# Delta rule: the second heads' queries products in another bank, the mixing matrices later, the modulation steps spread

## What was changed

The queries product of the second head of each lane is written to bank 3 instead of bank 1. There it waits for the decay of the first head (which reads bank 3) and no longer for the first head's mixing matrices. The filling matmuls, which keep TensorE occupied, write bank 2 instead of 3. VectorE makes all four systems in a row, then for each lane the first head's mixing matrices and the first inverse, then the second heads' mixing matrices. The eight modulation steps of a round stand at 1, 1, 2, 2, 2 ahead of the levels, where they stood at 4, 1, 1, 1, 1. Nothing is added to or taken from the arithmetic.

```diff
-        LEVEL_STEPS = ((4, 1, 1, 1, 1), (4, 1, 1, 1, 1))
+        LEVEL_STEPS = ((1, 1, 2, 2, 2), (1, 1, 2, 2, 2))
...
+        def queries_bank(L, a):
+            return L.bank[1 + 2 * a]
...
                         if a:
-                            pe.wait_ge(d["mixed"], at_head(r, n, 0))
+                            pe.wait_ge(d["decay"], at_head(r, n, 0))
                         for i, (jt, it) in enumerate(pairs):
-                            mm = pe.matmul(L.bank[1][:, i * P:(i + 1) * P], kT[:, jt * P:(jt + 1) * P],
+                            mm = pe.matmul(queries_bank(L, a)[:, i * P:(i + 1) * P], kT[:, jt * P:(jt + 1) * P],
                                            qT[:, it * P:(it + 1) * P], start=True, stop=True)
                         mm.then_inc(d["queries"], 1)
-                pe.wait_ge(d["decay"], at_head(r, 0, 0))
-                fill(pe, lanes[0].bank[3], 5)
+                pe.wait_ge(d["decay"], at_head(r, 0, 1))
+                fill(pe, lanes[0].bank[2], 5)
...
                         if s == 1:
-                            pe.wait_ge(d["mixed"], at_head(r, n, 1))
+                            pe.wait_ge(d["mixed"], at_head(r, n, 0))
...
                 for n, L in enumerate(lanes):
+                    pe.wait_ge(d["mixed"], at_head(r, n, 1))
                     pe.wait_ge(d["u_near"], at_lane(r, n))
...
                 def mixed(n, a):
-                    L, kq = lanes[n], lanes[n].bank[1]
+                    L, kq = lanes[n], queries_bank(lanes[n], a)
...
-                for n in range(2):
-                    system(n, 0)
-                for n in range(2):
+                for n, a in ORDER:
+                    system(n, a)
+                for n, L in enumerate(lanes):
                     mixed(n, 0)
-                for n in range(2):
-                    system(n, 1)
-                for n, L in enumerate(lanes):
-                    mixed(n, 1)
                     dve.wait_ge(d["level"], masked_level(r, n, 0))
                     dve.tensor_tensor(L.Y, C("ident_half").rearrange("p (o i) -> p o i", o=1).broadcast_to([P, 8, HALF]),
                                       L.level[:, 0, :, :], ALU.subtract).then_inc(d["first"], 1)
+                for n in range(2):
+                    mixed(n, 1)
                 ada_steps(0)
```

## The computation

```python
decay = jnp.exp(jnp.where(incl, g[..., :, None] - g[..., None, :], -jnp.inf))
a_mat = jnp.where(strict, jnp.einsum('bhnid,bhnjd->bhnij', k_beta, k) * decay, 0.0)
a_mat = a_mat + jnp.eye(CHUNK, dtype=q.dtype)
rhs = jnp.concatenate([v * beta[..., None], k_beta * jnp.exp(g)[..., None]], axis=-1)
sol = lax.linalg.triangular_solve(a_mat, rhs, left_side=True, lower=True)
attn = jnp.einsum('bhnid,bhnjd->bhnij', q, k) * decay
...
v_new = u_c - jnp.einsum('bhcd,bhde->bhce', w_c, state)
o_c = (jnp.einsum('bhcd,bhde->bhce', q_c * jnp.exp(g_c)[..., None], state)
       + jnp.einsum('bhij,bhje->bhie', attn_c, v_new))
```

## Where the time went without the edit

| | |
|---|---|
| median of 3 runs | 1166.95 us (1165.76 to 1169.86) |
| the profiled execution | 1165.85 us, its span 1164.0 us |
| PE busy | 1095.0 us (94%) |
| DVE busy | 855.5 us (73%) |
| ACT busy | 549.7 us (47%) |
| POOL busy | 149.7 us (13%) |
| mean granted TensorE clock | 0.989 |
| granted clock, 802 to 826 us | 1.00 |
| granted clock, 850 to 856 us | 0.72 |
| granted clock, 863 to 866 us | 0.61 |

### One profiled run, no edit

The page is one execution under the profiler, slowest core; times in us unless marked ns, Lnnn a source line. Parts: engine busy times, 40 slices in busy tenths (PEclk is TensorE's granted clock), DMA queues, the critical chain, the costliest instruction groups (busy, mean ns, idle before and its releaser), DMA issues. The chain is left out here.

```text
span 1164.0 us, 19531 instructions
## 1 busy us (share of the span) xinstructions
PE 1095.0 (94%) x7462; PEld 917.3 (79%) x7462; DVE 855.5 (73%) x1435; ACT 549.7 (47%) x989; POOL 149.7 (13%) x108
## 2 busy tenths in 40 slices
PE   5899899899999999999999999998989999999997
PEld 5687588687777788878778887888889777888886
DVE  5866788798897899965489947858596666855554
ACT  1253475534665534444477755442241435545442
POOL 0020131122512000001000002006051220000020
PEclk9998899999999999999999999999989999999999
DMA  8875445478764699965465553941011355955561
GB/s 314 289 267 210 128 145 162 153 245 292 241 200 157 204 347 339 345 217 190 130 208 175 176 189 95 323 143 57 21 38 40 110 174 164 330 190 172 190 186 58
DMA packets 143389, 221.56 MB, mean 190 GB/s; under 512 B 10850, under 2 KB 66615, under 8 KB 143169
## 3 DMA queue, kind: packets, MB, share of 16 engines
q1 hardware_dynamic: 140532, 216.39, 56.5%
q10 hardware_dynamic: 2765, 3.93, 1.0%
HBM read 219.24 MB, written 1.05 MB: 189 GB/s over the span
## 5 line engine op out<-in xcount | busy, mean ns | idle before, releaser
L574 ACT CAST w_parts<-ring 128x1024 fp32r<-128x1024 f32 (+2 forms) x288 | 289.8, 1036 | 233.7 <-DMA ring<-in_w_ffn_up 72.2
L579 DVE TENSOR_TENSOR w_parts<-ring,w_parts 128x1024 fp32r<-128x1024 f32 (+2 forms) x276 | 338.7, 1265 | 83.1 <-ACT w_parts L574 76.8
L620 PE MATMUL bank<-w_parts,lhs_hi 128*128 128x512 f32 (+2 forms) x960 | 382.7, 399 | 10.4 <-issue 5.8
L622 PE MATMUL bank<-w_parts,lhs_lo 128*128 128x512 f32 (+2 forms) x960 | 373.9, 390 | 0.0
L635 PE MATMUL bank<-w_parts,lhs_hi 128*128 128x512 f32 (+2 forms) x960 | 259.9, 389 | 5.5 <-DVE w_parts L579 5.5
L620 PEld LDWEIGHTS bank<-w_parts,lhs_hi 128*128 128x128 f32 x960 | 182.3, 190 | 51.9 <-issue 11.2
L635 PEld LDWEIGHTS bank<-w_parts,lhs_hi 128*128 128x128 f32 x960 | 178.0, 188 | 42.5 <-DVE w_parts L579 8.8
L622 PEld LDWEIGHTS bank<-w_parts,lhs_lo 128*128 128x128 f32 x960 | 182.3, 190 | 32.3 <-issue 1.0
L768 DVE SCALAR_TENSOR_TENSOR ada_acc<-ring,c_act,ada_acc 128x512 f32<-128x512 f32 x203 | 165.3, 814 | 13.5 <-DMA ring<-in_ada_w 3.4
L620 PE MATMUL bank<-w_parts,up_hi 128*128 128x512 f32 x176 | 68.7, 390 | 0.0
L622 PE MATMUL bank<-w_parts,up_lo 128*128 128x512 f32 x176 | 68.5, 389 | 0.0
(11 more groups left out here) (365 smaller groups left out, 1352.0 us busy)
## 6 DMA issues: line engine op xcount, KB each, us to landing
ring<-in_w_ffn_up SPq DMA_DIRECT2D x176, 256.0 KB, 4.3
ring<-in_w_ada SPq DMA_DIRECT2D x72, 512.0 KB, 5.0
ring<-in_ada_w SPq DMA_DIRECT2D x48, 512.0 KB, 5.1
ring<-in_w_ffn_down SPq DMA_DIRECT2D x44, 512.0 KB, 4.6
ring<-in_w_in SPq DMA_DIRECT2D x44, 512.0 KB, 4.5
ring<-in_dil_w_in SPq DMA_DIRECT2D x32, 512.0 KB, 4.5
ring<-in_nsa_w_in SPq DMA_DIRECT2D x20, 512.0 KB, 4.7
ring<-in_w_in SPq DMA_DIRECT2D x20, 416.0 KB, 4.3
```

The source lines that it names most:

```text
L574: eng.copy(hi, raw).then_inc(hi_ready, 1)
L579: eng.tensor_tensor(lo, raw, hi.bitcast(F32), ALU.subtract).then_inc(lo_ready[who], 1)
L620: pe.matmul(b, x_hi, w, start=(k0 + k == 0), stop=False)
L622: mm = pe.matmul(b, x_lo, w, start=False, stop=False)
```

## A guess before measuring

TensorE sets the pace in the levels and waits ahead of them for VectorE's first inverses. About 2.0 us in the first round and 1.4 us in the second sum to 3.4 us: 1163.5 us, 8 in 10 between 1161.0 and 1166.5.

## On the chip

Run time went down by 0.59%.

The changed kernel takes 1159.88 us (median of five runs, 1157.83 to 1162.53) against 1166.95 us before: a ratio of 0.9941, with a 95% interval of 0.9916 to 0.9966, so 7.1 us less, somewhere between 4.0 and 9.8. Timed again beside the kernel before, it gave 0.9962 (0.9947 to 0.9977), 4.4 us less. A gain of 4.0 to 6.2 us lies in both intervals. The range that was forecast began at 1161.0 us: the first of the two medians lies under it, the second, 1161.20 us, just inside.

The account below looks back on a forecast made before the run.

Parts of the forecast that it names:

- Systems in a row bring the first inverses forward: Ahead of the levels: third system starts 1.2 to 1.3 us earlier in the first round; second round gains 1.4 us.
- The modulation steps: First level, first round: one step there instead of four lets TensorE start the next level sooner, 0.6 to 0.8 us.
- the four steps cost nothing: First level, second round: no gain from moving steps, since TensorE ran that level at a lowered clock.
- the lowered clock: Second round, 0.72 and 0.61 for a few microseconds: may move the time either way by 1 to 2 us.
- Two steps at levels 3 to 5 fit beside the subtractions: Levels 3 to 5: two steps take about 1.5 us of vector time, within VectorE's idle 1.5 to 2.2 us.
- The opposite outcome: Three levels of each round: GpSimd's masks slow the second step, subtractions come late, clock drops; 1171 us, slower given 0.07.

## Afterwards

### Why the prediction was right and where it went wrong

**The main cause.** The kernel is faster because TensorE, which sets the pace of the delta rule, stands idle less there. The change takes three idle times away or shortens them: the wait for the first inverses (1.1 to 1.6 us a round), the one for VectorE's subtractions at the second level (0.8 us with the gaps behind it) and a pause in the fourth level (0.2 to 0.8 us). The order with the new bank pays nothing without the spread of the modulation steps, and the new order needs the new bank. With the order and the bank alone the kernel took 1165.88 us (ratio 0.9998 to before), with the steps spread alone 1165.53 us (0.9985), with both 1159.88 and 1161.20 us (0.9941 and 0.9962). With both, but the second heads' queries products back in bank 1, it took 1169.09 us (1.0023). In the traces the two rounds of the delta rule took 135.4 and 134.6 us before, 132.2 and 131.5 us after. What the order adds to the spread is shown less firmly. The times say 4 us (1165.53 against 1161.20 us, measured together), but their ratios' intervals overlap (0.9966 to 1.0004 and 0.9947 to 0.9977), and in the one trace with the spread alone the two rounds took 131.3 us, no more than with the whole change: the second round was 1.0 to 1.6 us longer, but the first had no stretch at half clock and was 2 us shorter.

**Systems in a row bring the first inverses forward: right, in place and size.** The prediction had the four systems made one after the other, with the mixing matrices behind them. It gave 1.2 to 1.3 us in the first round, because the third system would start when its keys are ready, and 1.4 us in the second, because the fourth can't start before the last decay. Measured from each round's start, lane 1's inverse came 1.14 us earlier in the first round and 1.44 to 1.64 us in the second. After the change the third system of the first round waits 0.75 us for its keys, and the fourth of the second round 0.55 and 0.22 us for the last decay in the two traces. That fourth system itself moved by 1.04 and 1.38 us; the rest of the gain came behind it. That the new bank leaves TensorE's path free was taken for granted in the sum; with the product put back in the old bank, lane 1's inverse of the first round came 21.21 us after the round's start instead of 16.04.

**The modulation steps: the term that was mis-sized.** The prediction gave 0.6 to 0.8 us for moving three of the four steps away from the first level of the first round, and said that in the second round the four steps cost nothing, since TensorE ran its first level at a lowered clock. With the spread alone, and compared between traces with the same clock, the first round fell by 1.75 us (63.50 to 61.75) and the second by 1.33 us (70.83 to 69.50): 3.1 us instead of 0.7. This is the traces' figure; the times of that kernel fell by 1.7 us, with an interval from 0.5 us more to 4.0 us less, and do not settle it. Two things were missed. First, the lowered clock of the second round was a matter of that one execution. A second trace of the same kernel had it in the first round, and there the wait of 0.32 us for VectorE stood in the second. Second, a pause of TensorE of 0.20 to 0.84 us, for which no engine is named, stood in the fourth level of every round with four steps in front. It went from the levels when the steps were spread, and also when the weights' refills were held back behind the levels. So four steps in a row have a second price in the traces: they free ring slots early, and the pause goes with the weights that are fetched then. Holding the refills back alone did not shorten the kernel (1166.73 us, ratio 1.0001); its trace has stretches at half clock in the first level of both rounds.

About this the Trainium skill, in Runtime: NRT & Kernel Launch, section Instruction fetch mechanics, says that instructions come in blocks of 16 KiB by a DMA queue that the sequencer drives, and that the fetch is hidden by the pace of issue. The trace agrees on the 16 KB loads, of which one begins near 812.9 us. On the hiding it agrees only in part: TensorE paused 0.74 us with nothing to wait for, 2 us behind the end of a burst of weights, and the pause went when the burst was moved, though it isn't shown that the load of instructions is the link.

**Two steps at levels 3 to 5 fit beside the subtractions: right.** The five levels took 29.0 to 29.4 us in the second rounds with the spread, against 30.35 us before at the same clock, and no wait of TensorE for VectorE was left between the levels. VectorE's two steps took 2.43 us beside GpSimd's masks in one level, not 1.5, and still cost nothing. The opposite outcome, 1171 us because of such meetings, didn't come.

**The clock takes back part of the first round.** The prediction let the lowered clock move the time either way by 1 to 2 us. It went against the change, by 2.0 to 2.7 us: both traces of the changed kernel have two stretches at half clock in the first round. That round took 63.5 to 63.8 us, no less than before, although at full clock it is 60.78 us, as the changed kernel with three more filling matmuls in TensorE's idle time showed. The stretch at the first level follows an idle time of 1.75 us, and filling it took both stretches away. The Trainium skill, TensorE: Matmul & The Clock Gate, section HAM oscillation — how this bites in real kernels, says that waits between groups of matmuls lower the clock, so that the next group starts at half rate. By that rule filled waits keep the clock; the trace agrees at that place, with a clock of 0.58 from 793 to 797 us without the fillings and 1.00 with them. It does not follow for each wait by itself. In the first trace of the kernel before, the same wait of 1.75 us was followed by a clock of 1.00. And with the three fillings the second round lost its stretch too (0.72 from 849 to 855 us, then 1.00 at that place), behind unfilled waits of 1.5 and 0.5 us that had not changed.

**The sum.** The order's 2.6 to 2.8 us and the steps' 3.1 us make 5.8 us. Two stretches of half clock in the first round of the changed kernel take 3.0 us of that (63.76 less 60.78). All four traces share a stretch near 852 us; each trace of the kernel before has one more, with which its round was longer by 0.3 us (63.79 less 63.50) or 1.0 us (71.86 less 70.83). That leaves 3.1 to 3.8 us, where 2.4 to 3.9 us were measured between the two traces before and the two after. The forecast of 3.4 us for the whole is close to these traces by luck: a term that was 2.4 us too small, and a loss to the clock of about the same size that wasn't in the sum. The times say 7.1 us and, timed again, 4.4 us. The part of the kernel that the change doesn't touch took 1027.4 to 1031.4 us in ten traces, 1028.0 to 1028.6 before and 1027.4 to 1027.6 after. Scatter of that size can hold the rest; why the first timing came out at 7.1 us stays open. The lower end of the forecast range, 1161.0 us, is 1.1 us above the time measured.

### What to carry to other kernels

When the slow engine waits for a first result, look at what stands ahead of it and at what stands right behind it in the same queue: bringing the result forward paid nothing here (1165.88 us against 1166.57 before, ratio 0.9998) while four modulation steps stood behind it. A bank that two products share in turn can tie the order of two engines together; before reordering one, ask which product will wait for it. A row at a lowered clock hides waits, and the next execution may have it elsewhere, so a term should not be struck out because one trace hides it.

### What the runs showed of the hardware

- The half-clock stretches fell in different rounds in two traces of one kernel, but in the same three places of the delta rule in both traces of the changed one. A stretch in the first round cost about 1.5 us. With three filling matmuls more in each round none was left in either, also where the waits had stayed as they were.
- Three modulation steps on VectorE took 4.99 us beside GpSimd's masks (1.66 us each), and 0.75 us each alone. The Trainium skill, in SBUF — State Buffer, section SBUF: two separate sides, says that a VectorE operation with two inputs in SBUF and a GpSimd operation that reads SBUF exclude each other on a shared pair of ports. The trace agrees: the steps read two operands from SBUF and are slowed, while the subtractions, which read one operand from PSUM, took 0.67 to 0.69 us beside the same masks.
- TensorE paused for 0.20 to 0.84 us in a dense run of small matmuls while no engine held it up, and this hung on when 512 KB transfers of weights were under way. The kernels with fillings had such pauses too, up to 1.55 us, at other places, and the one with the spread steps alone had one of 0.55 us behind the levels; what decides their place is open.
